# Halving the token dimension at the stage borders of an eleven-stage block kernel

**Profile.** The page is one execution under the profiler, slowest core; times in us unless marked ns, Lnnn a source line. Parts: engine busy times, 40 slices in busy tenths (PEclk is TensorE's granted clock), DMA queues, the critical chain, the costliest instruction groups (busy, mean ns, idle before and its releaser), DMA issues.

```text
span 3085.2 us, 32323 instructions
## 1 busy us (share of the span) xinstructions
PE 2985.6 (97%) x12892; PEld 2374.1 (77%) x12892; DVE 1572.4 (51%) x2116; ACT 1095.8 (36%) x1555; POOL 199.5 (6%) x159
## 2 busy tenths in 40 slices
PE   7999999999999999999999999999989999999998
PEld 6888877577888777888776678888767777788876
DVE  6443256636442464442556554442665646666327
ACT  4232233534232353331325443322543434332225
POOL 1000010010000120000100010000210101000002
PEclk9999999999999999999999999999999999999999
DMA  4332223013332223333232023322222222322322
GB/s 132 98 97 96 82 79 93 22 42 98 100 96 96 75 69 109 96 100 98 72 80 62 30 77 98 97 96 96 69 86 84 88 82 75 110 96 96 100 80 80
DMA packets 201030, 264.71 MB, mean 86 GB/s; under 512 B 34887, under 2 KB 154033, under 8 KB 200881
## 3 DMA queue, kind: packets, MB, share of 16 engines
q1 hardware_dynamic: 200320, 262.46, 27.7%
q10 hardware_dynamic: 561, 0.19, 0.0%
HBM read 258.41 MB, written 2.10 MB: 84 GB/s over the span
## 4 chain that ended last, share of the span: by engine, by line
PE 83%; DVE 11%; ACT 3%; DMA 2%; issue 1%; SPq 0%; DVEq 0%; ACTq 0%
PE ps L446 25%; PE ps L447 25%; PE ps L448 25%; DVE Y L1227 2%; DVE WL L366 2%; DVE X L1284 2%; DVE HL L1227 2%; PE ps L746 2%; ACT WH L361 1%; PE ps L732 1%; PE ps L753 1%; DMA raw<-in_w_in 1%; PE ps L762 1%; PE ps L474 1%; DMA raw<-in_w_up 0%
## 5 line engine op out<-in xcount | busy, mean ns | idle before, releaser
L366 DVE TENSOR_TENSOR WL<-raw,WH 128x1024 fp32r<-128x1024 f32 (+1 forms) x490 | 595.1, 1216 | 1122.9 <-ACT WH L361 1122.3
L446 PE MATMUL ps<-HH,WH 128*128 128x512 f32 x2752 | 1087.9, 395 | 58.3 <-DVE WL L366 31.6
L448 PE MATMUL ps<-HL,WH 128*128 128x512 f32 x2752 | 1073.3, 390 | 0.0
L447 PE MATMUL ps<-HH,WL 128*128 128x512 f32 x2752 | 1073.2, 390 | 0.0
L361 ACT ACTIVATE WH<-raw 128x1024 fp32r<-128x1024 f32 (+1 forms) x490 | 511.0, 1044 | 1156.7 <-PE ps L448 1068.8
L446 PEld LDWEIGHTS ps<-HH,WH 128*128 128x128 f32 x2752 | 518.1, 188 | 192.2 <-DVE WL L366 57.0
L447 PEld LDWEIGHTS ps<-HH,WL 128*128 128x128 f32 x2752 | 518.2, 188 | 110.0 <-issue 4.8
L448 PEld LDWEIGHTS ps<-HL,WH 128*128 128x128 f32 x2752 | 517.8, 188 | 108.3
L446 PE MATMUL ps<-HIDH,WH 128*128 128x512 f32 x896 | 348.6, 389 | 0.0
L448 PE MATMUL ps<-HIDL,WH 128*128 128x512 f32 x896 | 348.5, 389 | 0.0
L447 PE MATMUL ps<-HIDH,WL 128*128 128x512 f32 x896 | 348.5, 389 | 0.0
(11 more groups left out here) (244 smaller groups left out, 2261.3 us busy)
## 6 DMA issues: line engine op xcount, KB each, us to landing
raw<-in_w_up SPq DMA_DIRECT2D x272, 256.0 KB, 3.1
raw<-in_w_down SPq DMA_DIRECT2D x112, 512.0 KB, 3.3
raw<-in_w_gate SPq DMA_DIRECT2D x176, 256.0 KB, 2.8
raw<-in_w_in SPq DMA_DIRECT2D x68, 512.0 KB, 3.6
raw<-in_w_ple_gate SPq DMA_DIRECT2D x24, 512.0 KB, 3.8
raw<-in_w_out SPq DMA_DIRECT2D x16, 512.0 KB, 3.4
raw<-in_w_rg_out SPq DMA_DIRECT2D x8, 512.0 KB, 3.3
raw<-in_w_o SPq DMA_DIRECT2D x8, 512.0 KB, 3.4
```

The source lines that it names most:

```text
L366: e.tensor_tensor(WL[u % NSPLIT][:, 0:n], raw[u % NRAW][:, 0:n], WH[u % NSPLIT][:, 0:n].bitcast(F32), ALU.subtract).then_inc(*low.done((u,)))
L446: e.matmul(o, wh, ah, start=start, stop=False)
L447: e.matmul(o, wl, ah, start=False, stop=False)
L448: return e.matmul(o, wh, al, start=False, stop=stop)
```

**Timings so far.**

- time, median of 3 runs: 3091.07 us (3089.91 to 3093.94)
- the profiled execution: 3086.98 us, span 3085.2 us, granted clock 0.993
- PE busy: 2985.6 us (97%), 12892 matmuls
- PEld busy: 2374.1 us (77%)
- DVE / ACT / POOL busy: 1572.4 us (51%) / 1095.8 us (36%) / 199.5 us (6%)

**Task.**

```python
for i in range(2):
    h = rmsnorm(x, g_ffn1_pre[i])
    x = x + 0.5 * rmsnorm(swiglu(h, w1_gate[i], w1_up[i], w1_down[i]), g_ffn1_post[i])   # "ffn"
    h = rmsnorm(x, g_mix_pre[i])                                  # "mix": attention, latent attention, conv
    ...
    x = x + rmsnorm(mixed, g_mix_post[i])
    h = rmsnorm(x, g_ffn2_pre[i])
    x = x + 0.5 * rmsnorm(swiglu(h, w2_gate[i], w2_up[i], w2_down[i]), g_ffn2_post[i])   # "ffn"
    h = rmsnorm(x, g_ple_pre[i])                                  # "ple"
    e = jax.nn.sigmoid(h @ w_ple_gate[i]) * (p[i] @ w_ple_proj[i])
    x = x + rmsnorm(e, g_ple_post[i])
# a second block once: "mix2" (pooling, RG-LRU), "ffn" (width 3072), "ple" with its own norms
```

**Patch.** At a border the 512 tokens are worked in two halves of 256. The held units of the last matrix are multiplied for the first half of the tokens, all eight banks, and then for the second; meanwhile ScalarE squares the first half's banks and copies them into Y (with the gain, which was VectorE's before), and VectorE adds the squares. The scale, the update of X, HH and HL follow by half, and the next stage's first group is also worked by half: first the first half of the tokens for all four units, then the second. Each half's sum of squares is one matmul of 256 columns with ones in place of three of 512; GpSimd adds no squares of a border any more, and the warm matmuls are gone. The first four weight units of a stage have four split tiles of their own, in memory that the hidden activations leave free, and are split before the border's arithmetic. A "ple" stage halves its second gate group in the same way and not its first products. The last stage begins with its gate group, in halves, and makes its embedding products after it. At the start of the program the input is also turned by halves, the constants arrive in two parts, and the sine and cosine tables are made later, in the first stage. The number of multiplications is unchanged otherwise.

```diff
+    def tiles(self):
+
+
+        own = {u: NSPLIT + i for s in range(1, len(STAGES)) for i, u in enumerate(self.first(s))}
+        tile, before, last, ring = [], [], {}, 0
+        for u in range(len(self.units)):
+            t = own.get(u, ring % NSPLIT)
+            ring += u not in own
+            tile.append(t)
+            before.append(last.get(t))
+            last[t] = u
+        return tile, before
...
+        for i, kb in enumerate((16, 52, 60, 68)):
+            WH.append(hid_tile(f"WH{NSPLIT + i}", [P, UNIT], kb, F32R))
+            WL.append(hid_tile(f"WL{NSPLIT + i}", [P, UNIT], kb + 4, F32R))
...
+        def tiles_free(e, u):
+
+            s = next((s for s in range(1, len(STAGES)) if u in first_units[s]), None)
+            if s and STAGES[s - 1] == "ffn":
+                e.wait_ge(*pe.at("unit", W[s - 1, "down", (11, 5, 9, 13)[tile_of[u] - NSPLIT]]))
+            elif s and STAGES[s - 1] == "mix":
+                e.wait_ge(*pe.at("unit", W[s - 1, "out", 0]))
+            elif before_in_tile[u] is not None:
+                e.wait_ge(*pe.at("unit", before_in_tile[u]))
 
         def split_high(e, u):
             n = W.size(u)
             e.wait_ge(*landed[u % NRAW].at(u))
-            if u >= NSPLIT:
-                e.wait_ge(*pe.at("unit", u - NSPLIT))
-            e.activation(WH[u % NSPLIT][:, 0:n], raw[u % NRAW][:, 0:n], ACT.Copy).then_inc(*high.done((u,)))
+            tiles_free(e, u)
...
+        def trio(e, o, wh, wl, ah, al, start, stop, skip=False):
+            e.matmul(o, wh, ah, start=start, stop=False, skip_group_check=skip)
+            e.matmul(o, wl, ah, start=False, stop=False, skip_group_check=skip)
+            return e.matmul(o, wh, al, start=False, stop=stop, skip_group_check=skip)
...
-        def tensor_squares(e, q, bank):
-            e.wait_ge(*pool.at("sum", q, DC - 3))
-            e.matmul(ps[bank][:], ones, ACC[:], start=True, stop=False)
-            for b in range(2):
-                e.wait_ge(*act.at("square", q, DC - 2 + b))
-                last = e.matmul(ps[bank][:], ones, SQ[b][:], start=False, stop=b == 1)
-            last.then_inc(*pe.done(("squares", q)))
-
-        def tensor_warm(e, n):
-            for _ in range(n):
-                e.matmul(ps[3][:, 0:3 * P], identr, masks[:].rearrange("p a b -> p (a b)"), start=True, stop=True)
...
+        def tensor_x_squares(e, s, h):
+            e.wait_ge(*vec.at("x_sum", s, h))
+            e.matmul(ps[7][:, part(h)], ones, TOTAL_X[h][:, part(0)], start=True, stop=True).then_inc(*pe.done(
+                ("x_squares", s, h)))
+
+        def tensor_y_squares(e, s, h, bank):
+            e.wait_ge(*vec.at("y_sum", s, h, DC - 1))
+            e.matmul(ps[bank][:, part(0)], ones, TOTAL_Y[h], start=True, stop=True).then_inc(*pe.done(
+                ("y_squares", s, h)))
+
+        def tensor_first_squares(e, s):
+
+            if STAGES[s] == "ple":
+                for b in range(4):
+                    e.wait_ge(*vec.at("gated", s, b))
+            else:
+                e.wait_ge(*y_at(s, 1, 0))
+            tensor_y_squares(e, s, 0, 0)
+
+        def tensor_second_squares(e, s, bank):
+            e.wait_ge(*(vec.at("gated", s, 1, bank) if STAGES[s] == "ple" else y_at(s, 1, bank)))
+            tensor_y_squares(e, s, 1, bank)
...
+        def tensor_first_group(e, s, name, cols, free, between=None):
+
+            units = first_units[s]
+            for h in range(2):
+                for kp, u in enumerate(units):
+                    wh, wl = high_of(u), low_of(u)
+                    if h == 0:
+                        e.wait_ge(*low.at(u))
+                    for i in range(4):
+                        if kp == 0 and h == 0:
+                            for wait in free[i]:
+                                e.wait_ge(*wait)
+                        for j in range(2):
+                            kc = 2 * kp + j
+                            if i == 0:
+                                e.wait_ge(*vec.at("h_low", s, h, kc))
+                            c = cols(i, j)
+                            last = trio(e, ps[i][:, part(h)], wh[:, c], wl[:, c], HH[:, kc, part(h)],
+                                        HL[:, kc, part(h)], kc == 0, kc == DC - 1)
+                        events = ([(name, s, i)] if kp == 3 else []) + ([("unit", u)] if i == 3 else [])
+                        if events and h:
+                            last.then_inc(*pe.done(*events))
+                        if s and h == 0 and kp == 1 and i == 1:
+                            tensor_second_squares(e, s - 1, 4)
+                    if h and kp == 2:
+                        e.wait_ge(*act.at("x_scale", s, 0))
+                        tensor_x_squares(e, s, 1)
+                if h == 0:
+                    if s == 0:
+                        e.wait_ge(*vec.at("x", 0, 1, 3))
+                    else:
+                        e.wait_ge(*(vec.at("gated", s - 1, 1, 7) if STAGES[s - 1] == "ple" else y_at(s - 1, 1, 7)))
+                    tensor_x_squares(e, s, 0)
+                    if between:
+                        between()
...
+        def tensor_last_rows(e, s, units, operand, ready, free):
+
+
+            tensor_first_rows(e, units, operand, ready, free)
+            nk = len(units)
+            held = range(nk - NSPLIT, nk)
+            for h in range(2):
+                order = ([(k, b) for k in held for b in range(4)] + [(k, b) for b in range(4, DC) for k in held]
+                         if h == 0 else [(k, b) for b in range(DC) for k in held])
+                for k, b in order:
+                    u = units[k]
+                    if h == 0 and b == 0:
+                        e.wait_ge(*low.at(u))
+                        for wait in ready(k):
+                            e.wait_ge(*wait)
+                    if h and k == held[0]:
+                        e.wait_ge(*y_at(s, 0, b))
+                    c = slice(b * P, (b + 1) * P)
+                    wide_h, wide_l = operand(k)
+                    last = trio(e, ps[b][:, part(h)], high_of(u)[:, c], low_of(u)[:, c], wide_h[:, part(h)],
+                                wide_l[:, part(h)], False, k == nk - 1, h == 1)
+                    events = ([("y", s, h, b)] if k == nk - 1 else []) + ([("unit", u)] if h and b == DC - 1 else [])
+                    if events:
+                        last.then_inc(*pe.done(*events))
+                    if h and b == 2 and k == nk - 1:
+                        tensor_first_squares(e, s)
...
+        def scalar_y_scale(e, s, h, bank):
+            e.wait_ge(*pe.at("y_squares", s, h))
+            inverse_root(e, RP[:, part(h)], ps[bank][:, part(0)], D, "y_scale", s, h)
+
+        def scalar_y_square(e, s, h, n, source):
+
+            target = TOTAL_Y[h]
+            if n:
+                i = y_place[s, h, n]
+                target = SQY[i % 2][:]
+                if i >= 2:
+                    e.wait_ge(*vec.at("y_sum", *y_order[i - 2]))
+            e.activation(target, source, ACT.Square).then_inc(*act.done(("y_square", s, h, n)))
+
+        def scalar_products(e, s, h, n):
+
+            e.wait_ge(*pe.at("y", s, h, n))
+            scalar_y_square(e, s, h, n, ps[n][:, part(h)])
+            e.activation(Y[:, n, part(h)], ps[n][:, part(h)], ACT.Copy, scale=post_gain(s, n)).then_inc(*act.done(
+                ("y", s, h, n)))
...
+        def scalar_input(e, s, h, m):
+
+            e.wait_ge(*vec.at("x", s, h, m))
+            for n in (2 * m, 2 * m + 1):
+                e.activation(HH[:, n, part(h)], X[:, n, part(h)], ACT.Copy, scale=pre_gain(s, n)).then_inc(*act.done(
+                    ("h_high", s, h, n)))
+            if m >= 2:
+                if m == 3 or h == 1:
+                    e.wait_ge(*vec.at("x_pairs", s, h, m - 2) if m == 3 else vec.at("x_pairs", s, 0, 2))
+            elif m == 1 and h:
+                e.wait_ge(*vec.at("x_pairs", s, 0, 3))
+            e.activation(two(TOTAL_X[h] if m == 0 else SQX[m % 2]), pair(X, m, h), ACT.Square).then_inc(*act.done(
+                ("x_square", s, h, m)))
+
+        def scalar_end(e, s):
 
             ln_exp_table(e)
+            for u in first_units[s + 1]:
+                split_high(e, u)
             for n in range(DC):
-                if n % 2 == 0:
-                    e.wait_ge(*pe.at("y", s, n // 2))
-                else:
-                    e.wait_ge(*vec.at("y", s, n))
-                scalar_square(e, ("y", s), n, ps[n][:])
-            todo = list(units)
-            split_high(e, todo.pop(0))
-            if len(todo) > 3:
-                split_high(e, todo.pop(0))
-            e.wait_ge(*pe.at("squares", ("y", s)))
-            inverse_root(e, RP, 4, D, "y_scale", s)
-            if s + 1 == LAST:
-                scalar_tokens(e, LAST, 6)
-            scalar_input(e, s + 1, todo)
-
...
-                    for b in range(2 * n0, 2 * n0 + 4):
-                        e.wait_ge(*pe.at("embedding", s, b))
```

(255 more changed lines are left out.)

516 lines of the change are left out of this document (244 added, 272 removed).

**Forecast.** TensorE was taken to bound the kernel, losing time at the borders: 160 us lost, minus 35 for halves, 55 for remaining waits and 9 for new sums, saves about 60 us, giving 3030 us (range 2985 to 3090).

**Outcome.** Run time stayed within half a per cent, down by 0.19%.

The changed kernel takes 3084.76 us (median of 20 runs, 3079.53 to 3093.0) against 3092.7 us before (20 runs, 3083.78 to 3097.04): a ratio of 0.9981, with a 95% interval of 0.9973 to 0.999. It is faster, by 8 us and not by 60.

What follows compares the result with a forecast made beforehand.

Steps and rivals of the forecast that it cites:

- The loss at the borders before: At all ten borders, if alike the first: about 16 us each beyond the products' steady pace, 160 us in all.
- Removing sums of squares and warm matmuls: At the borders: warm matmuls and most sums of squares leave TensorE's path; no separate saving, counted within the 160 us.
- Half-width matmuls: On TensorE: 1824 full matmuls become twice as many halves, costing 0 to 71 us more, taken as 35 us.
- The strongest way to the other side: Half-width matmuls held by their 188 ns weight load: 272 us extra, about 3265 us total; slower overall given 0.14.
- The waits that stay: At each border TensorE still waits 5 to 6 us for VectorE's and ScalarE's copies, squares and splits, 55 us in all.
- The early splits into own tiles: At the borders: splitting weight units early should end TensorE's waits for WL, 31.6 us in the trace before.
- The new sums: The changed kernel's new sums, counted as 9 us of added time.
- the start: At the program's start: may save a few us, not included in the sum.

**Why the prediction was wrong.**

The main cause: the change ended the waits that it was made for and made new ones of its own, because ScalarE and VectorE work in their written order and the change put splits of weight units, which wait for weight transfers, ahead of evacuations of PSUM banks, which TensorE waits for. Two orders turned, and nothing else, took the changed kernel from 3084.8 to 3035.7 us. The first takes the first half's banks between the splits of the next stage's first four units and alone gave 3058.6; the second evacuates a first group's banks ahead of the third split and alone gave 3063.1. The prediction, point by point, with the ten borders and the first group taken together:

- **The loss at the borders before, estimated at 160 us: right.** The stretches (the last 96 and first 96 products at each border, and the first group) take 612.2 us for 457.3 us of products, 155 us over. After the change they still lose 148 us: 24.5 for halves, 14.8 for sums and turning of tokens, and 109 for waits and lower clock. So 7 us were saved there and not 60.
- **Removing sums of squares and warm matmuls: they left TensorE, but that is not worth its amount by itself.** 68.2 us of them left. But the kernel before without its warm matmuls took 3088.8 us against 3090.4, no gain: 34.1 us of matmuls turned into 18.9 us of idle time and 11.9 us of lower clock. They stood in a wait of the chain, not on it. The prediction counted them right only inside a sum that also names the waits that remain.
- **Half-width matmuls, taken at 35 us (0 to 71): the size was 24.5 us.** They start 0.120 us apart, two for 0.240 against 0.2268 for one of 512 columns, and 1824 times 0.0134 is 24.5 us. The strongest way to the other side, a matmul held by its weight load of 188 ns, did not occur: the load is recorded at 191 ns in the changed kernel and matmuls still start every 120 ns. The Trainium skill, "TensorE: Matmul & The Clock Gate", section "Back-to-back issue gap", gives columns / 2.4 + 2.5 ns for the gap of an isolated matmul, which is 109 ns for 256 columns and 216 for 512, and about 131 ns at 512 columns for a sustained stream of weight loads and matmuls. The streams here take 120 and 227 ns, about 11 ns over the first and far over the second, and the measurement decides.
- **The waits that stay, estimated at 55 us: this is the step that failed.** They were 91.2 us of idle time and 17.8 us of lower clock, 109 us. The estimate took them at 5 to 6 us a border without following the order in which ScalarE and VectorE would do their work; they were about 10. At the first border ScalarE idled 6.5 us in three waits for weight units, with finished banks behind them in its order, and TensorE stood for 2.4 us; at its end VectorE split a third unit that came late and only then freed the bank, 2.8 us. With the banks taken between the splits, and ahead of the third split, idle time and lower clock were 56.3 + 8.9 = 65.2 us, and the time was 3035.7 us, near the 3030 predicted for the change.
- **The early splits into own tiles should end the waits for WL: wrong.** They were 36.0 us before and 40.4 after. Of the 40.4, about 15 were really waits for a PSUM bank and went when the bank was freed ahead of the split. Of the others 6 us stand in the first stage, where the kernel before had none, 9.5 in the second gate groups of the two "ple" stages, and 10 in the middles of the "mix" stages, which the change does not touch.
- **The clock was not in the sum.** TensorE's granted clock over the whole run went from 0.993 to 0.981. Of the stretches' time, 14.0 us more than before went to the lower level. It is not the half-width matmuls that bring it (the kernel before with halves: 1.5 us) but the bare waits: after 2.44 us without a matmul the starts were 0.21 us apart for 3.5 us. Not every such wait did it: five of the eight waits of this kind were followed by the lower level, three were not. The Trainium skill, "TensorE: Matmul & The Clock Gate", section "What's actually happening", says that activity releases the lower level; the kernel before without its warm matmuls agrees, with 15.7 us of lower clock for 3.8.
- **The new sums, taken at 9 us, and the start.** What is left of other matmuls is 14.8 us, which holds the turning of the tokens (about 3 us) too. The start, left out of the sum, brought 5.3 us, and the rest of the last stage behind its first 96 products gave 1.0 back. There VectorE scales the eight chunks of E (5.4 us) before its first update, and the output waits; this was not tried.

What stays open: the two borders behind a "ple" still lose about 16 us each in idle time (TensorE waits up to 6.3 us for the second half's sum of squares there), and no run took them apart. Nor is it shown why the second order gave 22 us where its trace is 14 us shorter.

**What to carry to other kernels.**

When work is moved to cover a wait, write down each engine's new order and look for an instruction that waits for a transfer ahead of one that frees a buffer: its wait becomes everybody's. A wait that the profile names after a weight may be for the bank that is freed just behind it in the same queue; turning the two is a cheap test, and here it was worth 22 us in the median (14 in the trace). Filler matmuls are no cost to be saved unless the wait under them goes too.

**What the runs showed of the hardware that was not expected.**

- Matmuls of 256 columns with a weight load of 128 x 128 each start 0.120 us apart, though the load is recorded at 0.19 us; halving costs 13 ns for each pair and nothing more.
- A wait of 2.4 us on TensorE was followed by 3.5 us at the lower clock, so it cost about 1.5 us beyond itself; with the wait gone, this was gone too. At three of eight such waits the lower clock did not follow.
- Some of VectorE's instructions with two inputs in SBUF took over twice their usual time before, beside GpSimd's adding of squares:

```profile
L1227 DVE SCALAR_TENSOR_TENSOR Y<-Y,par,RP x80: 735/746/1786, 392.1 to 3031.3; 128x512 f32<-128x512 f32 x80
L1284 DVE TENSOR_TENSOR X<-X,Y x80: 691/692/1674, 392.9 to 3032.1; 128x512 f32<-128x512 f32 x80
```

(least, median and longest ns, kernel before). Of the 80 additions to X, the 10 that took 1664 ns or more all overlapped a GpSimd instruction, and the 69 that overlapped none took 691 to 694 ns. With GpSimd's sums gone none takes over 693 ns (685 in the median). The Trainium skill, "SBUF — State Buffer", section "Who interferes with whom", says that a VectorE instruction with two inputs in SBUF contends with a GpSimd instruction that reads SBUF; the two traces agree, though no run here changed that alone.
